# Down projection with hidden activations stationary and weights streamed 512 columns wide, in a transformer layer on eight cores

## The chip, the cores and the metric

One Trainium2 chip, all 8 cores, one launch. The time is the device time of the slowest core in microseconds (us). Each core computes 256 of the 2048 tokens; the cores do not talk to each other. Everything that is said of the profile is of the slowest core of the profiled execution, core 2.

## The reference

One layer. A first sub-layer (Fourier mixing and neighbourhood attention behind one input projection, gated, projected and added to x) is followed by a convolutional feed-forward sub-layer, and a final norm. The change touches only the end:

```python
h2 = rms_norm(x, norm2_g)
up = depthwise_conv_seq(h2 @ w_up, conv_w, conv_b)      # w_up 1024 x 5632
val, gate = jnp.split(up, 2, axis=-1)
x = x + (jax.nn.silu(gate) * val) @ w_down              # w_down 2816 x 1024
return rms_norm(x, final_g)                             # over the 1024 channels of a token
```

x is (1, 2048, 1024) float32, so a core ends with 256 tokens of 1024 channels.

## The kernel before

Activations lie with channels on the 128 partitions and the core's tokens along the free axis (256 own tokens, or 258 with one neighbour on each side for the convolution). TensorE runs one long hand-written list of matrix products, and the other engines feed it.

**Weights** come in units of 512 KB (128 x 1024 float32), in the order gate, q, u, fa, v, k, nb, out, up (44 units), down (22 units). Every product is made of three matmuls on a split operand: a head (the value rounded to the type that TensorE takes in one pass) and a tail (the rest), as head x head, head x tail, tail x head (SPLIT). A unit s passes four stations, each a ring of three places (RAW = RING = 3): the DMA queue of SyncE loads it into w_raw (load_unit, L459) once the tail of unit s - 3 is made; ScalarE writes its head (head, L1026) once TensorE is done with unit s - 3; GpSimd subtracts to get the tail (w_tails, L527), but VectorE does that for the very last unit (L574); TensorE then uses it.

**Up units** take 24 matmuls of 258 columns each (L1333). Per pair of units, VectorE scales by the norm (up_scaled, L953) and does the outer taps of the convolution (L959, L960), ScalarE the centre tap (L1287) and silu (L1294), and the product becomes the hidden tile hid, head and tail, one per down unit (L966, L970, L1298). These use PSUM banks 4 to 7, the up units banks 0 to 3.

**Down units** (L1661): the unit is the stationary operand, 128 x 128 at a time, and 256 columns of hid stream past it. A unit feeds 8 output tiles m of 128 channels x 256 tokens, which share banks 0 to 3 in pairs, so 8 x 3 = 24 matmuls. Units 0 to 18 go unit by unit over all eight tiles. The last three units, all resident by then, go pair of tiles by pair of tiles, so that the pairs finish one after the other (y_mm).

**The end.** For each tile VectorE adds the residual x2 (L1000), ScalarE squares (L1320), VectorE adds up the squares of the first six tiles (L994). The sum over channels crosses partitions, so TensorE makes it with a matrix of ones (L1649). Then VectorE and ScalarE compute the reciprocal root with one Newton step (norm, L582 to L588, root L1030), VectorE puts it on a diagonal (L1010), TensorE spreads it over the partitions (L1674), ScalarE has multiplied y by the final gain meanwhile (L1323), VectorE multiplies pair by pair (L1017), and SyncE stores each pair of tiles, 256 KB (L518). The kernel ends when all stores have landed.

## Time and profile before

| what | us |
|---|---|
| median of the runs shown (518.34, 519.48) | 518.91 |
| the profiled execution's own time | 517.83 |
| its span on the slowest core (core 2) | 516.0 |
| spans of the eight cores | 507.4 to 516.0 |
| TensorE busy in the span | 476.8 (92%) |
| VectorE, ScalarE, GpSimd busy | 277.5, 276.9, 280.1 (54% each) |

Times in the profile count from the first instruction of the core. "PE" is TensorE's matmul side, PEld its weight loads, DVE VectorE, ACT ScalarE, POOL GpSimd, SPq the DMA queue of SyncE. The mean duration of one matmul in a group is a latency, from its start to its end; as matmuls are pipelined, their pace is the busy time over the count. Busy share is no measure of what bounds a stage: the chain of waits is.

### The profile page before, as it was taken

The numbers are of one execution on the slowest core, as the hardware profiler recorded it, in microseconds if no ns is written. First come the engines' busy times: TensorE is split into PE (matmuls) and PEld (weight loads), VectorE is DVE, ScalarE is ACT, GpSimd is POOL, SyncE is SP. The second block draws the span as 40 slices with busy tenths as digits, with TensorE's granted clock in tenths as the row PEclk, the third lists the DMA queues.
The fourth block names the chain that finished last, engine by engine and source line by source line (L and its number), as shares of the span: only waits on it lengthen the run. The fifth ranks groups of instructions, "written<-read, shape, count | busy, mean of one in ns | idle before, by whom it ended". The sixth has DMA issues, their size and how long they took to land.

```text
span 516.0 us, 8976 instructions; the slowest of 8 cores (507.4 to 516.0 us)
## 1 busy us (share of the span) xinstructions
PE 476.8 (92%) x3540; PEld 455.8 (88%) x3540; DVE 277.5 (54%) x609; ACT 276.9 (54%) x475; POOL 280.1 (54%) x136
## 2 busy tenths in 40 slices
PE   3977999999895999998998999999999999999993
PEld 2867999999894999996888998899999999999993
DVE  0678556965878952236784525655555555500025
ACT  4756288436573321226783565766665676533443
POOL 0006446733165231427432677788887988699840
PEclk9989799999987999999999999999999999999997
DMA  8988983217224112104452444466565555556522
GB/s 217 268 289 272 257 281 129 81 61 261 83 83 163 41 42 83 41 2 123 108 175 83 164 164 164 130 196 187 182 184 184 184 186 180 185 182 203 194 79 81
DMA packets 24233, 79.59 MB, mean 154 GB/s; under 512 B 2912, under 2 KB 6400, under 8 KB 23808
## 3 DMA queue, kind: packets, MB, share of 16 engines
q1 hardware_dynamic: 24192, 79.02, 48.9%
q8 instruction: 28, 0.46, 0.3%
q14 instruction: 13, 0.11, 0.1%
HBM read 77.96 MB, written 1.05 MB: 153 GB/s over the span
## 4 chain that ended last, share of the span: by engine, by line
PE 73%; DVE 10%; DMA 4%; ACT 4%; issue 3%; SPq 2%; POOL 2%; DVEq 0%; ACTq 0%
PE psum L1333 50%; PE psum L1661 10%; PE psum L1387 5%; DMA w_early<-in_weights 3%; PE psum L1561 3%; PE psum L1357 2%; ACT w L1026 2%; POOL w L527 2%; DVE at_f L747 2%; PE psum L1551 1%; DMA w_raw<-in_weights 1%; SPq L486 1%; DVE ho L741 1%; SPq L459 1%; DVE comb L649 1%
## 5 line engine op out<-in xcount | busy, mean ns | idle before, releaser
L527 POOL TENSOR_TENSOR w<-w_raw,w 128x1024 fp32r<-128x1024 f32 x106 | 254.6, 2410 | 198.0 <-ACT w L1026 197.8
L1026 ACT ACTIVATE w<-w_raw 128x1024 fp32r<-128x1024 f32 x107 | 113.1, 1059 | 112.2 <-PE psum L1333 60.8
L1333 PE MATMUL psum<-h,w 128*128 128x258 f32 x1056 | 127.1, 282 | 1.2 <-POOL w L527 1.2
L1333 PEld LDWEIGHTS psum<-h,w 128*128 128x128 f32 x1056 | 126.7, 189 | 1.5 <-POOL w L527 1.4
L1333 PE MATMUL psum<-hc,w 128*128 128x258 f32 (+1 forms) x696 | 93.4, 293 | 3.5 <-POOL w L527 3.2
L1333 PEld LDWEIGHTS psum<-hc,w 128*128 128x128 f32 x696 | 89.7, 197 | 5.6 <-DVE gates L607 3.4
L1661 PE MATMUL psum<-hid,w 128*128 128x256 f32 x528 | 60.9, 277 | 1.3 <-POOL w L527 0.7
L1661 PEld LDWEIGHTS psum<-hid,w 128*128 128x128 f32 x528 | 60.2, 188 | 1.9 <-POOL w L527 1.1
L953 DVE TENSOR_TENSOR upf<-psum,rstd 128x258 f32<-128x258 f32 x44 | 18.7, 426 | 48.2 <-PE psum L1333 48.2
L1333 PE MATMUL psum<-ho,w 128*128 128x480 f32 x192 | 42.7, 378 | 0.0
L1333 PEld LDWEIGHTS psum<-ho,w 128*128 128x128 f32 x192 | 35.4, 188 | 5.0
L1387 PE MATMUL psum<-tab,comb 128*128 128x130 f32 x256 | 29.8, 275 | 0.3 <-DVE comb L649 0.3
L1387 PEld LDWEIGHTS psum<-tab,comb 128*128 128x128 f32 x256 | 29.2, 191 | 0.5 <-DVE comb L649 0.5
L574 DVE TENSOR_TENSOR w<-w_raw,w 128x1024 fp32r<-128x1024 f32 x1 | 1.2, 1225 | 48.0 <-ACT w L1026 48.0
L1287 ACT ACTIVATE psum<-upf,late 128x256 f32<-128x256 f32 x44 | 24.3, 552 | 4.6 <-DVE upf L953 4.6
L536 POOL TENSOR_TENSOR bias<-bias,late 128x440 f32<-128x440 f32 x16 | 18.0, 1133 | 12.2 <-DMA bias<-in_bias 12.2
L1333 PE MATMUL psum<-at,w 128*128 128x258 f32 x192 | 23.6, 283 | 0.0
L1333 PEld LDWEIGHTS psum<-at,w 128*128 128x128 f32 x192 | 23.3, 189 | 0.0
L1357 PE MATMUL psum<-xg,w_raw 128*128 128x258 f32 x48 | 14.7, 472 | 8.5 <-DMA w_raw<-in_weights 7.7
L960 DVE SCALAR_TENSOR_TENSOR psum<-upf,late,psum 128x256 f32<-128x256 f32 x44 | 21.6, 490 | 1.6
L959 DVE SCALAR_TENSOR_TENSOR psum<-upf,late,psum 128x256 f32<-128x256 f32 x44 | 21.1, 480 | 1.7 <-ACT psum L1287 1.4
L1038 ACT ACTIVATE late<-st 128x1024 f32<-128x1024 f32 x16 | 16.9, 1058 | 8.3 <-DMA st<-in_x_all 5.9
(181 smaller groups left out, 585.3 us busy)
## 6 DMA issues: line engine op xcount, KB each, us to landing
w_raw<-in_weights SPq DMA_DIRECT2D x110, 512.0 KB, 4.4
st<-in_x_all SPq DMA_DIRECT2D x16, 512.0 KB, 11.7
bias<-in_bias SPq DMA_DIRECT2D x16, 220.0 KB, 2.7
w_early<-in_weights SPq DMA_DIRECT2D x4, 512.0 KB, 18.3
comb<-in_x_outer SPq DMA_DIRECT2D x1, 1920.0 KB, 9.2
tab<-in_tab SPq DMA_DIRECT2D x1, 1040.0 KB, 9.8
gates<-in_x_own SPq DMA_DIRECT2D x4, 258.0 KB, 8.0
x<-in_x_own SPq DMA_DIRECT2D x1, 1032.0 KB, 5.5
```

The lines of the kernel that those rows point to most:

```text
L527: G.tensor_tensor(place(s, 1), source(s), f32(place(s, 0)), ALU.subtract).then_inc(w_tail, 1)
L536: G.tensor_tensor(bias[:, n % 4], bias[:, n % 4], mask[:, n // 2 % HALVES], ALU.add).then_inc(bias_ready, 1)
L953: V.tensor_tensor(upf[:, j % 2, r], ps[:, tile_bank("up", i), 0:HALO], rstd2[:, :], ALU.mult).then_inc(up_f, 1)
L959: after(V.scalar_tensor_tensor(c, upf[:, j % 2, r, 0:OWN], conv[:, t, 0:1], c, ALU.mult, ALU.add))
L960: V.scalar_tensor_tensor(c, upf[:, j % 2, r, 2:2 + OWN], conv[:, t, 2:3], c, ALU.mult, ALU.add).then_inc(conv_done, 1)
L1026: nc.scalar.activation(place(s, 0), source(s), ACT.Copy).then_inc(w_head, 1)
L1038: nc.scalar.activation(spare, st[:, i % 2, part], ACT.Square, accum_out=norm_small[:, 0, part:part + 1]).then_inc(sq_done, 1)
L1287: nc.scalar.activation(taps(j, r), upf[:, j % 2, r, 1:1 + OWN], ACT.Identity, scale=conv[:, t, 1:2], bias=conv[:, t, 3:4]).then_inc(centre ...
L1333: last = mm(dst, left(x, k), right(z, k), start=start and n == 0 and (x, z) == SPLIT[0], stop=stop and n == len(ks) - 1 and (x, z) == SPLI ...
L1357: last = mm(dst, source(s)[:, k], xg[:, k], start=k == 0, stop=k == KD - 1)
L1387: ins = mm(ps[:, bank, r * HALF_K:(r + 1) * HALF_K], comb[:, n % TAKEN, 2 * cs + r, m * P:(m + 1) * P], position_table(tab)[:, n, 2 * cs + r],
L1661: last = mm(dst, left(x, m), hid[:, z, k], start=k == 0 and m % 2 == 0 and (x, z) == SPLIT[0], stop=k == FK - 1 and (x, z) == SPLIT[-1], s ...
```

## The change

The roles of the operands in the down projection are exchanged. The stationary operand is now 128 tokens of a hidden tile, and 512 columns (channels) of the weight unit stream past it. The output of the projection has tokens on the partitions: four tiles b of 128 tokens x 512 channels, one PSUM bank each, b = 2 j + h for the 128 tokens j and the half h of the channels. A unit is 4 x 3 = 12 matmuls. The residual x2 is not added by VectorE afterwards: before the first down unit TensorE writes it, transposed against the identity, into the four banks (16 transposes of 128 x 128), and the products accumulate on top. The last three units go bank by bank.

With tokens on the partitions, the squares of a token lie along the free axis: ScalarE squares a bank and sums in one instruction, the five small steps per 128 tokens (VectorE, ScalarE's root among them) give the reciprocal root as one number per partition, and no matmul is needed in the norm. The gain is a 128 x 1024 tile (512 KB) that is loaded ahead of up unit 2's weights, and multiplied by -0.5 by VectorE. The first half of each row block is multiplied by the gain on VectorE, scaled by ScalarE and stored from ScalarE's DMA queue; the second half is scaled and gained in one VectorE instruction and stored from SyncE's. The output leaves as (2, 128, 1024) instead of (8, 128, 256). The vecs tile is 8 columns (32 bytes a partition) shorter, and so all tiles allocated behind it start 32 bytes earlier.

```diff
             return ps[:, 4 + 2 * (j % 2) + r, 0:OWN]
-        def down_out(m):
-            return ps[:, m // 2, m % 2 * OWN:(m % 2 + 1) * OWN]
+        def down_out(b):
+            return ps[:, b, 0:BANK]
+        def half_row(t, b):
+            return t[:, b % 2 * BANK:(b % 2 + 1) * BANK]
         def halo_out(part, r):
...
             sp.dma_start(x2.rearrange("p k t -> p (k t)"), a["x_own"]).then_inc(xr_in, 16)
             for s in range(FIRST["nb"] + 2 * RAW, UNITS):
                 load_unit(s)
-            for p in range(KD // 2):
-                sp.wait_ge(y_scaled, p + 1)
-                sp.dma_start(out[2 * p:2 * p + 2].rearrange("m p t -> p m t"), y[:, 2 * p:2 * p + 2]).then_inc(stored, 16)
-            sp.wait_ge(stored, 16 * KD // 2)
+                if s == FIRST["up"] + 1:
+                    sp.wait_ge(unit_done, FIRST["out"])
+                    sp.dma_start(gain[:, :], a["gain"]).then_inc(gain_in, 16)
+            for j in range(TOKEN_TILES):
+                sp.wait_ge(y_second, j + 1)
+                sp.dma_start(half_row(out[j], 1), half_row(y[:, j], 1)).then_inc(stored, 16)
+            sp.wait_ge(stored, 16 * 2 * TOKEN_TILES)
         @block.gpsimd
         def _(pool):
...
             hidden_tail(FK - 1)
             w_tails(UNITS - 1)
-            def add_square(m):
-                if m:
-                    dve.wait_ge(sq_done, SQ_Y + m + 1)
-                    if m > 1:
-                        dve.wait_ge(y_added, m - 1)
-                    V.tensor_tensor(sq_y[:, :], sq_y[:, :], sq2[:, m % 2, 0:OWN], ALU.add).then_inc(y_added, 1)
-            for m in range(KD):
-                dve.wait_ge(y_mm, m // 2 * 2 + 2)
-                V.tensor_tensor(y[:, m], down_out(m), x2[:, m, 1:1 + OWN],
-                                ALU.add).then_inc(y_done, 1)
-                if m % 2 and m < KD - 1:
-                    for i in (m - 1, m):
-                        add_square(i)
-            dve.wait_ge(sum_mm, 4)
-            mean, root, t, r = (norm_small[:, j, 0:OWN // P] for j in range(1, 5))
-            norm(N_Y, ps[:, 4:4 + OWN // P, 0], mean, root, t, r)
-            for j in range(OWN // P):
-                V.tensor_scalar(rstd_diag[:, j], ident[:, :], r[:, j:j + 1], None, ALU.mult).then_inc(diag_done, 1)
-            dve.wait_ge(sum_mm, 5)
-            rstd_f = ps[:, 6, 0:OWN]
-            rstd_f = bass.AP(rstd_f.tensor, rstd_f.offset, [rstd_f.ap[0], [0, 2], [1, OWN]])
-            for p in range(KD // 2):
-                pair = y[:, 2 * p:2 * p + 2]
-                dve.wait_ge(y_gained, 2 * p + 2)
-                V.tensor_tensor(pair, pair, rstd_f, ALU.mult).then_inc(y_scaled, 1)
+            dve.wait_ge(gain_in, 16)
+            V.tensor_scalar(gain[:, :], gain[:, :], -0.5, None, ALU.mult).then_inc(gain_halved, 1)
+            dve.wait_ge(gain_halved, 1)
+            for j in range(TOKEN_TILES):
+                first, mean, root, t, r = (norm_small[:, i, j:j + 1] for i in range(1, 6))
+                dve.wait_ge(sq_done, SQ_Y + 2 * j + 1)
+                after(V.tensor_scalar(first, norm_small[:, 0, 2 * j:2 * j + 1], 1.0 / D, EPS, ALU.mult, ALU.add))
+                V.tensor_tensor(half_row(y[:, j], 0), down_out(2 * j), half_row(gain, 0), ALU.mult).then_inc(y_gained, 1)
+                dve.wait_ge(sq_done, SQ_Y + 2 * j + 2)
+                V.tensor_scalar(mean, norm_small[:, 0, 2 * j + 1:2 * j + 2], 1.0 / D, first, ALU.mult, ALU.add).then_inc(mean_done, 1)
+                dve.wait_ge(root_done, N_Y + j + 1)
+                after(V.reciprocal(root, root))
+                after(V.scalar_tensor_tensor(t, root, mean, root, ALU.mult, ALU.mult))
+                V.tensor_scalar(r, t, 3.0, root, ALU.subtract, ALU.mult).then_inc(norm_done, 1)
+                dve.wait_ge(norm_done, norms.index(N_Y + j) + 1)
+                V.scalar_tensor_tensor(half_row(y[:, j], 1), down_out(2 * j + 1), r, half_row(gain, 1), ALU.mult,
+                                       ALU.mult).then_inc(y_second, 1)
         @block.scalar
         def _(act):
...
                     head(FIRST["down"] + k + RING)
             nc.scalar.activation(stat[:, 0, 0:1], ones[:, 0:1], ACT.Sqrt)
-            for m in range(KD):
-                act.wait_ge(y_done, m + 1)
-                if m >= 3:
-                    act.wait_ge(y_added, m - 2)
-                nc.scalar.activation(sq2[:, m % 2, 0:OWN] if m else sq_y[:, :], y[:, m], ACT.Square).then_inc(sq_done, 1)
-            square_root(N_Y, norm_small[:, 2, 0:OWN // P], norm_small[:, 1, 0:OWN // P])
-            for m in range(KD):
-                nc.scalar.activation(y[:, m], y[:, m], ACT.Copy, scale=gf[:, m:m + 1]).then_inc(y_gained, 1)
+            def output_square(b):
+                act.wait_ge(y_mm, b + 1)
+                if b:
+                    act.wait_ge(sq_done, SQ_Y + b)
+                nc.scalar.activation(square_room[:, :], down_out(b), ACT.Square,
+                                     accum_out=norm_small[:, 0, b:b + 1]).then_inc(sq_done, 1)
+            def output_root(j):
+                square_root(N_Y + j, norm_small[:, 3, j:j + 1], norm_small[:, 2, j:j + 1])
+            def output_scale(j):
+                first = half_row(y[:, j], 0)
+                act.wait_ge(y_gained, j + 1)
+                act.wait_ge(norm_done, norms.index(N_Y + j) + 1)
+                nc.scalar.activation(first, first, ACT.Copy, scale=norm_small[:, 5, j:j + 1]).then_inc(y_first, 1)
+                act.wait_ge(y_first, j + 1)
+                nc.scalar.dma_start(half_row(out[j], 0), first).then_inc(stored, 16)
+            output_square(0)
+            output_square(1)
+            output_root(0)
+            output_square(2)
+            output_scale(0)
+            output_square(3)
+            output_root(1)
+            output_scale(1)
         @block.tensor
         def _(pe):
...
                 last.then_inc(unit_done, 1)
             pe.wait_ge(mean_done, N_X2 + 1)
-            steps = [(k, range(KD)) for k in range(FK - RING)]
-            pairs = [range(2 * p, 2 * p + 2) for p in range(KD // 2)]
-            steps += [(k, pair) for pair in pairs for k in range(FK - RING, FK)]
-            def sum_squares(squares, start, stop):
-                for j in range(OWN // P):
-                    ins = mm(ps[:, 4 + j, 0:1], squares[:, j * P:(j + 1) * P], ones[:, 0:1], start=start, stop=stop)
-                return ins
-            for k, tiles in steps:
-                left = unit(FIRST["down"] + k)
+            for b in range(2 * TOKEN_TILES):
+                j, h = divmod(b, 2)
+                pe.wait_ge(up_f, 2 * FK - 4 + b + 1)
+                for i in range(KD // 2):
+                    mm(ps[:, b, i * P:(i + 1) * P], x2[:, KD // 2 * h + i, 1 + j * P:1 + (j + 1) * P], ident[:, :],
+                       start=i == 0, stop=False, is_transpose=True, skip_group_check=True)
+            banks = range(2 * TOKEN_TILES)
+            steps = [(k, banks) for k in range(FK - RING)]
+            steps += [(k, (b,)) for b in banks for k in range(FK - RING, FK)]
+            def rows(s, part, b):
+                return w[:, s % RING, part, KD // 2 * (b % 2):KD // 2 * (b % 2 + 1)].rearrange("p k c -> p (k c)")
+            for k, some in steps:
+                s = FIRST["down"] + k
+                wait_tail(pe, s)
                 pe.wait_ge(hid_tail, k + 1)
-                for m in tiles:
-                    if k == 0 and m % 2 == 0:
-                        pe.wait_ge(up_f, 2 * FK - 4 + m // 2 + 1)
-                    dst = down_out(m)
+                for b in some:
+                    j = b // 2
                     for x, z in SPLIT:
-                        last = mm(dst, left(x, m), hid[:, z, k], start=k == 0 and m % 2 == 0 and (x, z) == SPLIT[0],
+                        last = mm(down_out(b), hid[:, z, k, j * P:(j + 1) * P], rows(s, x, b), start=False,
                                   stop=k == FK - 1 and (x, z) == SPLIT[-1], skip_group_check=True)
                     if k == FK - 1:
                         last.then_inc(y_mm, 1)
                 if k < FK - RING:
                     last.then_inc(unit_done, 1)
-            pe.wait_ge(y_added, KD - 3)
-            sum_squares(sq_y, True, False)
-            for m in pairs[-1]:
-                pe.wait_ge(sq_done, SQ_Y + m + 1)
-                last = sum_squares(sq2[:, m % 2], False, m == KD - 1)
-            last.then_inc(sum_mm, 1)
-            pe.wait_ge(diag_done, OWN // P)
-            mm(ps[:, 6, 0:OWN], ones[:, :], rstd_diag.rearrange("p j t -> p (j t)"), start=True, stop=True).then_inc(sum_mm, 1)
 def tile_units(w):
```

## Rows read from the trace of the kernel before

**Rows 1.** Page: TensorE's busy time and instructions; its granted clock in 40 slices.

```profile
PE 476.8 (92%) x3540; PEld 455.8 (88%) x3540; DVE 277.5 (54%) x609; ACT 276.9 (54%) x475; POOL 280.1 (54%) x136
...
PEclk9989799999987999999999999999999999999997
```

**Rows 2.** Chain of waits, 420 to 516 us: start us, us, what.

```profile
449.90 2.40 POOL w L527
...
452.35 43.82 PE psum L1661 x384
...
496.25 1.07 ACT w L1026
...
498.62 7.09 PE psum L1661 x60
...
505.73 0.43 DVE y L1000
```

**Rows 3.** Timeline of the end: start us, us, engine, line, out<-in, count.

```profile
507.75 0.16 DVE L582 TENSOR_SCALAR norm_small<-psum 128x2 f32<-128x2 f32 x1 [1.26 <-PE psum L1649]
...
508.18 0.17 DVE L584 RECIPROCAL norm_small<-norm_small 128x2 f32<-128x2 f32 x1 [0.27 <-ACT norm_small L1030]
508.38 0.16 DVE L585 TENSOR_TENSOR norm_small<-norm_small 128x2 f32<-128x2 f32 x1
...
510.44 2.48 DVE L1017 TENSOR_TENSOR y<-y,psum 128x512 f32<-128x512 f32 x4 [0.79 <-PE psum L1674]
511.15 2.17 SPq L518 DMA_DIRECT2D out_y<-y  x4
```

**Rows 4.** Timeline where the up units end and the down units start.

```profile
443.56 8.34 PE L1661 MATMUL psum<-hid,w 128*128 128x256 f32 x72
443.76 0.43 DVE L953 TENSOR_TENSOR upf<-psum,rstd 128x258 f32<-128x258 f32 x1 [1.21 <-PE psum L1333]
```

**Rows 5.** Timeline of TensorE's transposes ahead of attention (ten from start to start).

```profile
229.58 1.04 PE L1509 MATMUL psum<-ident,vT 128*110 128x128 f32 x8
...
230.67 1.04 PE L1509 MATMUL psum<-ident,vT 128*110 128x128 f32 x8
```

**Rows 6.** TensorE's timelines: 256 columns, 480 columns, and 256 of plain float32.

```profile
455.75 41.08 PE L1661 MATMUL psum<-hid,w 128*128 128x256 f32 x361
...
200.22 5.34 PE L1333 MATMUL psum<-ho,w 128*128 128x480 f32 x24
205.40 3.04 PE L1333 MATMUL psum<-hc,w 128*128 128x256 f32 x24
...
253.33 1.89 PE L1561 MATMUL psum<-pT,v 110*128 110x256 f32 x8
```

**Rows 7.** Timeline of ScalarE in the down stage: heads of two weight units.

```profile
474.49 1.06 ACT L1026 ACTIVATE w<-w_raw 128x1024 fp32r<-128x1024 f32 x1 [1.66 <-PE psum L1661]
...
477.21 1.06 ACT L1026 ACTIVATE w<-w_raw 128x1024 fp32r<-128x1024 f32 x1 [1.66 <-PE psum L1661]
```

**Rows 8.** Weight loads issued from 440 to 500 us.

```profile
DMA to landing us min/median/max: 3.1/3.4/4.7
```

**Rows 9.** Answers by line: ns min/median/max of one, first and last start us.

```profile
L1275 ACT ACTIVATE sq<-psum x8: 377/378/379, 292.0 to 314.7; 128x258 f32<-128x258 f32 x8
...
L959 DVE SCALAR_TENSOR_TENSOR psum<-upf,late,psum x3: 479/479/489, 441.2 to 446.6; 128x256 f32<-128x256 f32 x3
...
L1000 DVE TENSOR_TENSOR y<-psum,x x8: 412/418/427, 499.6 to 506.1; 128x256 f32<-128x256 f32 x8
...
L1017 DVE TENSOR_TENSOR y<-y,psum x4: 678/678/686, 510.4 to 512.2; 128x512 f32<-128x512 f32 x4
```

**Rows 10.** Timeline of ScalarE: a square that also sums along the row.

```profile
44.89 1.06 ACT L1038 ACTIVATE late<-st 128x1024 f32<-128x1024 f32 x1
45.86 0.19 ACT L1038 ACTIVATION_READ_ACCUMULATOR late<-st 128x1 f32 x1
```

**Rows 11.** The output stores of SyncE's queue.

```profile
DMA to landing us min/median/max: 2.2/2.4/2.7
```

More of the change, by code:

```diff
@@ L84 @@
 DFT_TILES = 2 * KD
+TOKEN_TILES = OWN // P
 WHOLE = 7
@@ L132, in encoder @@
         ones = alloc(whole, "ones", [P, P])
-        vecs = alloc(whole, "vecs", [P, 5 * KD])
+        vecs = alloc(whole, "vecs", [P, 4 * KD])
         late = alloc(whole, "late", [P, 2 * FK * 4 + HALVES * KEYS])
@@ L148, in encoder @@
         spare = late[:, 0:D]
-        g1, g2, gf = (vecs[:, i * KD:(i + 1) * KD] for i in range(3))
-        b_gate = vecs[:, 3 * KD:5 * KD]
+        g1, g2 = (vecs[:, i * KD:(i + 1) * KD] for i in range(2))
+        b_gate = vecs[:, 2 * KD:4 * KD]
         gate = gates[:, 0:2 * KD * HALO].rearrange("p (m t) -> p m t", t=HALO)
@@ L207, in encoder @@
             x2 = alloc(ctx, "x2", [P, KD, HALO])
-            y = alloc(ctx, "y", [P, KD, OWN])
+            y = alloc(ctx, "y", [P, TOKEN_TILES, D])
             sq2 = alloc(ctx, "sq2", [P, 2, HALO])
@@ L213, in encoder @@
             rstd2 = alloc(ctx, "rstd2", [P, HALO])
-            sq_y = alloc(ctx, "sq_y", [P, OWN])
-            rstd_diag = alloc(ctx, "rstd_diag", [P, OWN // P, P])
+            gain = alloc(ctx, "gain", [P, D])
+            square_room = alloc(ctx, "square_room", [P, BANK])
         const_in, tab_in, xo_in, xr_in, stored = (
@@ L224, in encoder @@
         w_tail, w_tail_dve = sem("w_tail"), sem("w_tail_dve")
-        dve_step = sem("dve_step")
+        dve_step, norm_done = sem("dve_step"), sem("norm_done")
         filled = sem("filled")
@@ L255, in encoder @@
             sem(s) for s in ("up_f", "centred", "conv_done", "silu_done", "prod_done", "hid_head", "hid_tail"))
-        y_mm, y_done, y_gained, y_scaled = sem("y_mm"), sem("y_done"), sem("y_gained"), sem("y_scaled")
-        y_added, diag_done = sem("y_added"), sem("diag_done")
+        gain_in, gain_halved, y_mm, y_gained = sem("gain_in"), sem("gain_halved"), sem("y_mm"), sem("y_gained")
+        y_first, y_second = sem("y_first"), sem("y_second")
         SQ_OUTER = 1 + FOLD * NT
@@ L264, in encoder @@
         N_OWN, N_TILE, N_OUTER, N_X2, N_Y = 0, 1, 5, 6, 7
+        norms = (N_OWN, N_OUTER, N_X2, N_Y, N_Y + 1)
         V_CUTS, K_CUTS = 10, 3
@@ L587, in norm @@
                 after(V.tensor_scalar(t, t, -0.5, 1.5, ALU.mult, ALU.add))
-                after(V.tensor_tensor(dst, dst, t, ALU.mult))
+                V.tensor_tensor(dst, dst, t, ALU.mult).then_inc(norm_done, 1)
+                dve.wait_ge(norm_done, norms.index(event) + 1)
             V.memset(ones[:, :], 1.0).then_inc(filled, 1)
@@ L1758 @@
         "x_all": xs[mirrored].reshape(NT, P, FOLD * D),
-        "vecs": np.concatenate([t.reshape(-1, P).T for t in (norm1_g[0], norm2_g[0], final_g, b_gate[0])], axis=1),
+        "vecs": np.concatenate([t.reshape(-1, P).T for t in (norm1_g[0], norm2_g[0], b_gate[0])], axis=1),
+        "gain": np.tile(final_g.reshape(1, D), (P, 1)),
         "conv": taps.reshape(4, 2 * FK, P).transpose(2, 1, 0).reshape(P, -1),
@@ L1804 @@
     args = {name: nc.dram_tensor(f"in_{name}", t.shape, F32, kind="ExternalInput").ap() for name, t in maps[0].items()}
-    out = nc.dram_tensor("out_y", (KD, P, OWN), F32, kind="ExternalOutput").ap()
+    out = nc.dram_tensor("out_y", (TOKEN_TILES, P, D), F32, kind="ExternalOutput").ap()
     encoder(nc, args, out)
@@ L1808 @@
     r = _run(nc, arrays, core_ids=list(range(CORES)))
-    y = [np.asarray(r.results[c]["out_y"]).reshape(D, OWN).T for c in range(CORES)]
+    y = [np.asarray(r.results[c]["out_y"]).reshape(OWN, D) for c in range(CORES)]
     return np.concatenate(y, axis=0).reshape(x.shape)
```

## The prediction

> **What bounds the kernel now.** I read the page first. TensorE is busy for 476.8 of 516.0 us and its granted clock stands at full speed (2.4 GHz) in every slice from the middle to the last one [rows 1], so the time is TensorE's list of matmuls plus what stands before and behind it. Then the chain of waits, which says where other engines get onto the path. From 452.35 us on it is the down projection's matmuls, with a hole from 496.16 (where the first 384 end) to 498.62 in which the last unit's head (1.07 us) and tail are made; TensorE fills 12 matmuls of it. The last 60 end at 505.71, and everything after that is the final norm and the stores [rows 2]. Third, the timeline of the end: 507.75 to 510.44 us is a chain of small steps on four engines, then four 512-element multiplies one behind the other, and a last store; 516.0 less 505.71 gives 10.3 us in which TensorE does next to nothing [rows 3]. The change touches two stretches: the down stage (443.56 to 505.71, 62.15 us) and this end (10.3 us).
>
> **The down stage: pace of the matmuls.** Columns streamed stay the same: 528 x 256 = 264 x 512. What can change is the time per column. Now 361 matmuls of 256 columns take 41.08 us end to end, 113.3 ns each (41.08 less one latency of 0.28, over 360) where 256 columns at 2.4 GHz are 106.7 ns, so 6.6 ns are over [rows 6]. No row shows 512 columns of this type. The bounds: (a) plain float32 streams 256 columns in two passes, which is 512 column times; eight of them are in 1.89 us, less 0.38 for the drain of the last, over 7: 216 ns [rows 6]. (b) If the 6.6 ns are a fixed price per matmul, 213.3 + 6.6 = 220 ns. (c) If they grow with the columns, 226.7. (d) The 480-column matmuls stand 24 in 5.18 us (from 200.22 to the next group's 205.40), 215.8 ns, 15.8 over their 200; per column that makes 230 ns for 512 [rows 6]. I take 223, the middle of 216 and 230, with both ends in the range. The nearest row in width is (d), the nearest in operands and place is (b), and they pull to opposite sides.
>
> **The seeds.** 16 transposes at 109 ns (ten take 1.09 us from start to start) are 1.74 us of new work on TensorE [rows 5]. They lie on the path, ahead of the first down unit. Bank 3 has to wait until VectorE has read the last up unit, at 443.76 + 0.43 = 444.19, but twelve transposes from 443.56 on last until 444.87, so this wait costs nothing [rows 4]. Part of the 1.74 comes back: now the down units start at 443.56, three of them would be through at 443.56 + 3 x 2.72 = 451.72, and TensorE sits until 452.35, because ScalarE gets to the fourth unit's head only behind the last hidden tiles and GpSimd's tail is done at 452.30 [rows 2, 4]. With seeds the fourth unit is needed at 443.56 + 1.74 + 3 x 2.68 = 453.3, so this stall of 0.6 us is gone. The next tails follow at 454.7 and about 457.2, needed at 456.0 and 458.7. The price if that cover failed is what it is now, 0.6 us.
>
> **Sum to the last matmul.** Unit: 12 x 0.223 = 2.68 us. 443.56 + 1.74 + 19 x 2.676 = 496.14, against 496.16 now: even. The hole stays: the last head waits for unit 18 (1.07 us), VectorE's tail follows, 2.46 us to 498.60 as now [rows 2]; bank 0's first six matmuls (1.34 us) lie in it as twelve of half the width do now. Then 30 x 0.223 = 6.69, and 0.17 us of drain (0.28 less 0.11): 505.46, against 505.71. Gain 0.25 us. With 216 ns it is 2.0 us, with 230 a loss of 1.6 (258 matmuls on the path x 7 ns = 1.8).
>
> **The weight ring.** A faster TensorE must still be fed. One place of w_raw turns in landing 3.4 + head 1.06 + tail 2.40 us, 6.9 with the handovers, and serves every third unit, 3 x 2.68 = 8.0 us [rows 2, 7, 8]; with the longest landing of 4.7 it is 8.2, and 1.7 us of slack between tail and use takes that. The spacing of the heads is 2.72 us (474.49 to 477.21), and ScalarE says that TensorE released it [rows 7]. Cost nothing; if every landing were the longest, 0.05 us a unit, which the slack covers.
>
> **The gain tile.** 512 KB on SyncE's queue ahead of up unit 2's weights, queued before all later loads. Its wait has been met long before. A load as large lands in 3.4 us, so weights behind it could be up to 3.4 us late once [rows 8]. A head starts the moment TensorE frees its place, the tail is done 3.5 us later and is used two units (5.4 us) after the head's start; these 1.9 us of slack and the 1.1 by which the ring is faster than TensorE (8.0 less 6.9) cover 3.0 of it. Cost nothing to 0.4 us, I take 0. VectorE's multiply by -0.5 (128 x 1024, under twice L1017's 0.68) runs in the last units, where VectorE has only the last tail to make, and is over before bank 0 is squared. VectorE's norms before this one keep their instructions. Tiles behind vecs move by 32 bytes: no row prices that; I take 0 with 1 us either way.
>
> **The end.** Now, from 505.71 to the last multiply's end at 510.44 + 2.48 = 512.92: 7.21 us [rows 2, 3]. After: the last bank is squared and summed by ScalarE. 258 elements from PSUM take 0.378, 1024 take 1.06, so 512 are 0.59, and the sum is out 0.10 after the instruction (45.86 + 0.19 less 44.89 + 1.06) [rows 9, 10]: 0.71 with the handover. Five small steps: the mean to the reciprocal's start, root within, is 508.18 - 507.75 = 0.43, then three steps of 0.20 each [rows 3]: 1.03. Then one scalar_tensor_tensor of 512: 0.479 at 256, and 512 against 256 costs 0.678 - 0.418 = 0.26 more on VectorE, 0.74 [rows 9]. Together 2.48 us: a gain of 4.7. ScalarE's scale of the first half runs beside it and takes no longer. The earlier banks are 9 x 0.223 = 2.0 us apart, which holds bank 2's square (0.7), the first row block's scale (0.6) and ScalarE's store issue (0.4, as SyncE's): 1.8 with handovers, so bank 3's square, which is queued behind ScalarE's wait for its own scaled half and the store, starts on time with 0.2 us to spare. From the last multiply's end to the end of the span it is 516.0 - 512.92 = 3.1 us: issue, a landing of 2.4, and the closing [rows 3, 11]. I keep it: last stores of 256 KB each are in flight together before and after. ScalarE's queue has issued nothing here, so a store from it has no row: from 0.4 us better (no issue behind another) to 2.4 us worse (if ScalarE were held until a landing and the last square with it).
>
> **Total.** 0.25 + 4.7 = 4.95 us off a span of 516.0: 511.05, or 512.9 with the profiled execution's own 517.83. That execution stands 1.1 us under the median of 518.91, from which the same step leads to 514.0. I predict 513.5, 1.0% below the median.
>
> **Rivals.** (A) 512 columns hide more. Pace 216: 1.8 us better, 511.7. For it: float32's two passes [rows 6]. The Trainium skill, TensorE: Matmul & The Clock Gate, section "Back-to-back issue gap", gives an isolated gap of N/2.4 + 2.5 ns, an estimate of 215.8 here, and its "LDWEIGHTS" section the load of 128 columns as 128/1.2 = 106.7 ns, as long as a 256-column matmul and half as long as a 512-column one. By that rule the 480-column matmuls should stand at 202.5 ns, and the trace has 215.8, so it is not fully borne out. (B) The overhead grows with the columns. Pace 230: 1.8 us worse, 515.3. For it: the 480-column row, at full clock and uninterrupted. (C) The second queue costs. ScalarE's issue takes longer than the 0.6 us that bank 3's square leaves it, or its stores land later: up to 2.4 us, 515.9. Against it: SyncE's issues follow one another in 0.6 us, paced by VectorE [rows 3]. (D) Slower: the streamed operand is taken at two column times for each column, as plain float32 is (216 ns for 256 columns). Its place is the down stage, its price (2 x 216 - 223) x 258 = 54 us, 567 us. It decides from a mean pace of 242 ns on, where the 4.95 us are used up. Against it: both operands keep the type that makes the 256-column matmuls take 113 ns. (E) The reordering doesn't shorten the end, because the stores' landing and not the norm sets it: then 517 to 519. Against: each of the four multiplies starts when the one before ends, and the stores are issued behind them [rows 3].
>
> **Numbers.** Chances: forecast 0.58, A 0.14, B 0.13, C 0.08, D 0.02, E 0.03, and 0.02 for a gain beyond A that reaches 508.5. The range takes in A, B, C, the 32 bytes and the spread of the runs (518.3 to 519.5): 510.5 to 517.0. What a measurement here can tell from no change is about 2%, which is 508.5 and 529.3. Faster by over 2%: 0.03; slower by over 2%: 0.02; within: 0.95.
>
> **What would show it.** Right: 264 matmuls of 512 columns at 216 to 230 ns; 16 transposes in 1.7 us right behind the last up unit; no stall at the fourth down unit; the hole of some 1.1 us idle before the last unit unchanged; last matmul to last VectorE multiply 2.5 us; the span's end 5.6 us after the last matmul. Wrong: a clock at 1.2 GHz inside the down stage; heads that wait for landings through the whole stage with TensorE behind them; ScalarE's issue of the first store pushing the last square; a down stage that differs from 62 us by over 2.

## The result and the profile after

The changed kernel took 516.77 us in the median of 43 runs, against 518.56 for the kernel before in 42 runs beside them. The ratio is 0.9963, with a 95% interval of 0.9948 to 0.9978: faster by 0.2 to 0.5% (1.9 us by that ratio, 1.8 between the two medians). The forecast was 4.95 us less (1.0%) and a time of 513.5. The time lies inside the range that was given (510.5 to 517.0), the sign is right, and the gain is less than half of the one forecast. (On the chips of the later experiments both kernels took 525 to 537 us, because the granted clock stood at 0.81 there for parts of the earlier stages, in some runs on one die above all; in every core from which a down stage is read below it stood at 1.00, 2.4 GHz, in that stage, and for changed_again, aligned_256, seeds_in_hole and one_queue, where it fell below that in the down stage of some cores, no ratio of whole times is given.)

The page after names the groups that answer to those shown before [rows 1]:

```profile
span 516.1 us, 8434 instructions; the slowest of 8 cores (507.1 to 516.1 us)
...
PE 476.5 (92%) x3278; PEld 443.0 (86%) x3278; DVE 272.1 (53%) x599; ACT 275.6 (53%) x470; POOL 280.0 (54%) x136
...
PEclk9998899999987999999999999999999999999998
...
L1686 PE MATMUL psum<-w,hid 128*128 128x512 f32 x264 | 62.4, 396 | 0.8 <-DVE w L585 0.6
```

TensorE has 262 instructions fewer and is busy for as long as before (476.5 against 476.8 us). The down matmuls alone, with as many columns as before, went from 60.9 us, in the page before

```profile
L1661 PE MATMUL psum<-hid,w 128*128 128x256 f32 x528 | 60.9, 277 | 1.3 <-POOL w L527 0.7
```

to 62.4 us. Their timeline on core 1, the slowest (start, length of the group, count), answers to [rows 2, 4 and 6]:

```profile
445.43 1.91 PE L1667 MATMUL psum<-ident,x 128*128 128x128 f32 x16
447.09 54.15 PE L1686 MATMUL psum<-w,hid 128*128 128x512 f32 x231
501.43 0.97 PE L1686 MATMUL psum<-w,hid 128*128 128x512 f32 x3 [0.19 <-POOL w L538]
503.00 7.26 PE L1686 MATMUL psum<-w,hid 128*128 128x512 f32 x30 [0.61 <-DVE w L585]
```

The reader is to see four things. The 16 transposes take 447.09 - 445.43 = 1.66 us and nothing waits at the fourth unit. The 231 matmuls then run without a gap, at (54.15 - 0.40) / 230 = 233.7 ns; from start to start the trace has a fixed pattern of 231, 231 and 238, 233.3 ns in the mean. The hole before the last unit is as before (unit 18 ends at 500.55, the last 30 start at 503.00). And the stage, from the first transpose to the end of the last matmul at 510.27, is 64.84 us where it was 62.15.

The end on the same core, which answers to [rows 3, 9 and 11]:

```profile
510.30 0.60 ACT L1322 ACTIVATE square_room<-psum 128x512 f32<-128x512 f32 x1 [0.80 <-PE psum L1686]
510.80 0.20 ACT L1322 ACTIVATION_READ_ACCUMULATOR square_room<-psum 128x1 f32 x1
511.02 0.21 DVE L1010 TENSOR_SCALAR norm_small<-norm_small 128x1 f32<-128x1 f32 x1 [1.22 <-ACT square_room L1322]
...
511.51 0.16 DVE L1012 RECIPROCAL norm_small<-norm_small 128x1 f32<-128x1 f32 x1 [0.27 <-ACT norm_small L1031]
...
512.21 0.75 DVE L1017 SCALAR_TENSOR_TENSOR y<-psum,norm_small,gain 128x512 f32<-128x512 f32 x1
512.27 0.72 ACT L1332 ACTIVATE y<-y,norm_small 128x512 f32<-128x512 f32 x1 [0.79 <-DVE norm_small L1015]
513.02 0.36 ACTq L1335 DMA_DIRECT2D out_y<-y  x1
```

From the last matmul to the last multiply it is 512.96 - 510.27 = 2.7 us (7.2 before), and to the end of the span 516.1 - 510.27 = 5.8 (10.3 before). Over the eight cores, read in the same way from the start of the first down matmul and the end of the last, the stage was 61.4 to 62.5 us before, mean 61.8, and is 63.2 after with 1.66 of transposes ahead, 64.85; the end was 10.3 to 11.2, mean 10.65, and is 5.8 to 6.1, mean 5.9. That is +3.0 and -4.75 us, in sum -1.75.

The sum comes out at the measured difference, but one stage that was not meant to change did change. The 480-column matmuls of the attention stage stand in groups of 24 [rows 6]; from the start of such a group to the next it was 5.18 us before, and now it is 207.43 - 202.18 = 5.25:

```profile
202.18 5.42 PE L1354 MATMUL psum<-ho,w 128*128 128x480 f32 x24
207.43 3.05 PE L1354 MATMUL psum<-hc,w 128*128 128x256 f32 x24
```

From start to start that is 215.9 ns a matmul before and 219.0 after, on all eight cores, and the stretch from the first to the last of the 192 went from 61.4 to 62.06 us on every core: +0.7 us on TensorE's path. With it the three parts give -1.1 us, at the edge of the interval of the measured difference (-1.1 to -2.7). What the stages in between add cannot be told: the start of the down stage differs by 9 us among the cores of one execution.

### The profile page after: what moved, and what is told of

The parts are those of the page before. It is cut to its first block, busy times and chain, and to the rows that moved or that the text cites. A ratio compares the mean times of both kernels' runs of the same rounds, so it can differ in the third digit from the quotient of the medians.

```text
span 516.1 us, 8434 instructions; the slowest of 8 cores (507.1 to 516.1 us)
## 1 busy us (share of the span) xinstructions
PE 476.5 (92%) x3278; PEld 443.0 (86%) x3278; DVE 272.1 (53%) x599; ACT 275.6 (53%) x470; POOL 280.0 (54%) x136
## 4 chain that ended last, share of the span: by engine, by line
PE 71%; DVE 10%; DMA 8%; ACT 4%; issue 3%; SPq 2%; POOL 2%; DVEq 0%; ACTq 0%
PE psum L1354 47%; PE psum L1686 12%; PE psum L1408 5%; DMA st<-in_x_all 4%; DMA w_raw<-in_weights 3%; PE psum L1582 3%; ACT w L1027 2%; DVE at_f L759 2%; POOL w L538 1%; PE psum L1572 1%; DVE ho L753 1%; SPq L466 1%; PE psum L1530 1%; DMA bias<-in_bias 1%; SPq L508 1%
## 5 line engine op out<-in xcount | busy, mean ns | idle before, releaser
L1027 ACT ACTIVATE w<-w_raw 128x1024 fp32r<-128x1024 f32 x107 | 113.3, 1060 | 118.2 <-PE psum L1354 65.7
L1686 PE MATMUL psum<-w,hid 128*128 128x512 f32 x264 | 62.4, 396 | 0.8 <-DVE w L585 0.6
L1686 PEld LDWEIGHTS psum<-w,hid 128*128 128x128 f32 x264 | 49.3, 188 | 13.4 <-DVE w L585 1.0
L965 DVE TENSOR_TENSOR upf<-psum,rstd 128x258 f32<-128x258 f32 x44 | 18.7, 426 | 48.5 <-PE psum L1354 48.5
```

The costliest lines, as they stand in the source:

```text
L965: V.tensor_tensor(upf[:, j % 2, r], ps[:, tile_bank("up", i), 0:HALO], rstd2[:, :], ALU.mult).then_inc(up_f, 1)
L1027: nc.scalar.activation(place(s, 0), source(s), ACT.Copy).then_inc(w_head, 1)
L1686: last = mm(down_out(b), hid[:, z, k, j * P:(j + 1) * P], rows(s, x, b), start=False, stop=k == FK - 1 and (x, z) == SPLIT[-1], skip_group ...
```

## Experiments

After the result there were two open questions: why 512 columns take 233 ns, and whether seeds and second queue cost what was forecast. The theories on the pace: the width itself (W), the roles of the operands or the engines that write the weight ring (R), three matmuls in a row into one full bank (B), and later the places of the two operands in memory (P), against the order in which the operands change (Q) or something else in the full kernel (C, the context).

**Matmuls by themselves.** The kernel bench_widths leaves out the layer and runs only groups such as these:

```python
for i in range(48):   # 512 columns, then with a new bank each time
    mm(ps[:, i // 3 % 4, 0:512], stat[:, i % 8], strm[:, i // 2 % 2, 0:512], **flag(i))
for i in range(48):
    mm(ps[:, i % 4], stat[:, i % 8], strm[:, 0, 0:512], start=True, stop=True)
```

> A kernel that leaves out the whole layer and only runs matmuls in groups of 48 on weights from memory: the split type with 128 to 512 columns, then 512 columns with a new bank for each matmul, with one stationary tile throughout, with a 64-column stationary tile, 256 columns into half banks, plain float32 and bf16 at 256 and 512, and last 512 columns while ScalarE and GpSimd write other places of the streamed tile. Theory W (the width itself sets the pace: 512 columns of this type cost more than twice 256): in quiet groups 256 columns at about 113 ns, 480 at 216, 512 at 233. Rival R (the roles or the writers in the full kernel slow it): 512 columns at 216 to 220 ns in the quiet group, and 233 only in the last group with writers. Rival B (three matmuls in a row into one full bank collide): 233 in the plain group and 216 to 220 where each matmul has a new bank.

TensorE's timeline, in which the start of a group less the start of the one before it, over the count, is the pace:

```profile
31.94 5.94 PE L78 MATMUL psum<-strm,stat 128*128 128x256 f32 x48
...
68.80 10.56 PE L88 MATMUL psum<-strm,stat 128*128 128x480 f32 x48
79.20 10.89 PE L90 MATMUL psum<-strm,stat 128*128 128x496 f32 x48
89.92 11.07 PE L92 MATMUL psum<-strm,stat 128*128 128x512 f32 x48
100.83 11.04 PE L94 MATMUL psum<-strm,stat 128*128 128x512 f32 x48
111.71 11.04 PE L96 MATMUL psum<-strm,stat 128*128 128x512 f32 x48
...
139.38 20.89 PE L102 MATMUL psum<-strm,stat 128*128 128x256 f32 x96
160.10 41.36 PE L104 MATMUL psum<-strm,stat 128*128 128x512 f32 x96
...
206.54 10.52 PE L108 MATMUL psum<-half 128*128 128x512 bf16 x48
216.71 11.24 PE L111 MATMUL psum<-strm,stat 128*128 128x512 f32 x48
```

512 columns of the split type settle at 226.7 ns (for L94, (111.71 - 100.83) / 48), 480 take 217. A new bank each time (L94) changes nothing and neither do engines that write the same tile (L111, 226.7 once it has settled): B is out, and R as a collision of writes too. W is half right: the type costs 13 ns over its 213.3 with nothing else running, but not 20. bf16 with 512 columns stands at (10.52 - 0.38) / 47 = 215.7 ns. A plain float32 matmul (L102, L104) appears twice, 96 entries for 48, each at 216 or 429 ns, so it costs four column times for each column.

**Halves, banks in turn, another source.** Three edits of the changed kernel (quiet_stream streams another tile and so leaves the weights out of the product):

```diff
# cols_256
-last = mm(down_out(b), hid[:, z, k, j * P:(j + 1) * P], rows(s, x, b), ...)
+for part in (slice(0, 256), slice(256, 512)):
+    for x, z in SPLIT: last = mm(down_out(b)[:, part], ..., rows(s, x, b)[:, part], ...)
# banks_in_turn
-for b in some:
-    for x, z in SPLIT:
+for x, z in SPLIT:
+    for b in some:
# quiet_stream
-rows(s, x, b)
+h2.rearrange("p z k t -> p (z k t)")[:, x * 2064 + b % 2 * BANK:x * 2064 + (b % 2 + 1) * BANK]
```

> The changed kernel, with each product of 512 columns made as two of 256 into the two halves of the bank, everything else as changed. Theory W: 528 matmuls at 113.3 ns, so 227 for 512 columns instead of 233.3; 516 halves on the path x 3.3 ns = 1.7 us faster than the changed kernel. Rival R (role or place of the operands sets it): 117 ns each and no gain.

> The changed kernel with the four banks inside and the three products of the split outside, so that each matmul of units 0 to 18 goes to another bank than the one before; the last three units still go bank by bank. Theory W: pace stays 233 ns. Rival B: it falls to 216 to 220 ns, the down stage 3 to 4 us shorter.

> The changed kernel with the streamed operand of the down stage read from h2, which nobody writes in that stage, instead of from the weight ring (this leaves the weights out of the product, but not their loading, heads and tails). Theory W: pace stays 233 ns. Rival R in the form of a collision with the writes of ScalarE and GpSimd into the ring: 216 to 220 ns.

The halves came out slower, not faster, in the stage: 64.9 us from first to last down matmul on all cores where the changed kernel has 63.2, a pace of 120.0 ns; in the whole 0.9994 (0.9972 to 1.0015) of the kernel before. So a 256-column matmul takes 113.3 ns in one arrangement and 120.0 in another: the width alone doesn't explain it, and W falls as the whole cause. Banks in turn: 63.2 us, as changed. Another source: 62.6 us, 231 ns, with ScalarE and GpSimd working on the ring as ever. Both B and the collision are refuted in the full kernel too; that another source, at another place, moved the pace by 2 ns pointed to theory P.

**Places.** The shorter vecs tile moved the hidden tiles, which the change made stationary, by 32 bytes against the weight ring. bench_offsets varies both operands' starts, pad_32_bytes gives the 32 bytes back, before_plus_32 moves the kernel before:

```diff
-vecs = alloc(whole, "vecs", [P, 4 * KD])
+vecs_room = alloc(whole, "vecs", [P, 5 * KD])
+vecs = vecs_room[:, 0:4 * KD]
```

> Leaves out the whole layer and runs only matmuls of the split type in groups of 36, in the order of the changed kernel (two with the same streamed tile, then one with another), of 256 and 512 columns, with the start of the streamed and of the stationary operand put 0, 32, 64, 128, 256 and 384 bytes into an aligned tile. Theory P (place: the changed kernel's hidden tiles start 32 bytes off a 64-byte step, because a tile ahead of them got 32 bytes shorter): 512 columns at 226.7 ns with both operands aligned, and 233 with the stationary one at 32 bytes. Rival Q (the order of the operands, two and one, makes 233 by itself): 233 at every offset.

> The changed kernel with the 32 bytes given back behind vecs, so that all tiles behind it lie where they lay before. Theory P: pace of the down stage from 233.3 to 226.7 ns, 258 x 6.6 ns = 1.7 us less there, and the 480-column matmuls back from 225 to 222 ns (192 x 3 ns = 0.6 us); in all 2.3 us faster than the changed kernel. Rival Q: no difference in the down stage.

> The kernel before with 32 bytes more behind vecs, so that all tiles behind it start 32 bytes off a 64-byte step, as in the changed kernel. Theory P: its down stage slows from 113.3 to about 117 to 120 ns a matmul, 2 to 3.5 us. Rival Q: it stays at 113.3.

bench_offsets, with the stationary tile 64 and then 128 bytes on (256 columns), and with the streamed one 0, 32 and 64 bytes on (512 columns):

```profile
52.02 4.25 PE L92 MATMUL psum<-strm,stat 128*128 128x256 f32 x36
56.11 4.43 PE L94 MATMUL psum<-strm,stat 128*128 128x256 f32 x36
...
86.14 8.32 PE L108 MATMUL psum<-strm,stat 128*128 128x512 f32 x36
94.30 8.57 PE L110 MATMUL psum<-strm,stat 128*128 128x512 f32 x36
102.70 8.41 PE L112 MATMUL psum<-strm,stat 128*128 128x512 f32 x36
```

512 columns stood at 226.7 ns wherever both operands lay alike in 256 bytes (0 and 0, 0 and 256, 32 and 32, 384 and 384) and at 228.9 to 233.3 ns where not; 256 columns at 113.3 in one place (stationary tile 64 bytes on) and at 117.8 to 120 elsewhere. In the full kernels, padded and then before with 32 bytes more:

```profile
454.95 53.14 PE L1687 MATMUL psum<-w,hid 128*128 128x512 f32 x231
```

```profile
452.87 54.89 PE L1662 MATMUL psum<-hid,w 128*128 128x256 f32 x462
```

Padding brings 233.3 to 229.0 ns and the stage from 63.2 to 62.1 us on six of the eight cores (two had a stall of over 1 us); the whole is 0.9941 (0.9913 to 0.9969) of the kernel before, an interval that overlaps the changed kernel's own, so the gain is shown in the stage and not in the whole. The 32 bytes slow the kernel before from 113.3 to 118.3 ns (the row gives (54.89 - 0.28) / 461 = 118.5 with its start), its stage from 61.8 to 63.96 us, and the whole by 1.0030 (1.0004 to 1.0057). Q falls: the place counts, in both kernels. The 480-column matmuls of the attention stage follow the 32 bytes too: at full clock their groups stand at 215.9 ns in the kernel before and in the padded one, at 219.0 in the changed one and in each variant of it that is not padded, and at 218 in before_plus_32. So the 32 bytes cost the changed kernel 192 x 3.1 ns = 0.6 us there.

**The exact loops at the exact addresses.** A first try at equal places, aligned_256 (128 bytes ahead of the hidden tiles on top of the padding), was made on wrong sums: each tile takes a multiple of 32 bytes, and with that the distance of the hidden tiles from the weight ring, taken in 256 bytes, is 192 before, 160 in the changed kernel, 192 padded, 224 in before_plus_32, and was 64, not 0, in aligned_256. (It is the start of hid less that of the ring throughout: streamed less stationary in the kernel before, stationary less streamed in the changed one. So the 64 bytes at which 256 columns were fast in bench_offsets are 192 in the sense of the kernel before.) The expectations of aligned_256 and bench_places count 64 bytes too few.

> The changed kernel with the 32 bytes given back and 128 bytes put ahead of the hidden tiles, so that stationary and streamed tile start at the same place in 256 bytes. Theory P: 226.7 ns for 512 columns, as in the quiet groups with equal places, 258 x 6.6 ns = 1.7 us less than changed_again in the down stage, and 0.6 us from the 480-column matmuls. Rival Q: 229 or more, as with the 32 bytes alone.

> Leaves out the whole layer: weight ring and hidden tiles at the addresses of the full kernel, nothing else running, and three units' worth of matmuls in the exact loops of the down stage before (72 of 256 columns) and after (36 of 512), with the hidden tiles put at 0, 32, ... 224 bytes into a 256-byte step; the changed order also with the stationary tile held for two matmuls and the streamed one changed. The kernel before has them at 128, the changed one at 96. Theory P (places alone): the groups give back the full kernels' paces, 113.3 ns at 128 in the order before, 233.3 at 96 in the changed one, 229 at 128, 233.3 at 0; some place may give 226.7 or less. Rival C (context: engines that write the ring, state left by what ran before): the groups give other numbers than the full kernel at the same place, for instance 226.7 at 0.

```profile
143.97 8.55 PE L135 MATMUL psum<-w,room 128*128 128x512 f32 x36
152.37 8.40 PE L140 MATMUL psum<-w,room 128*128 128x512 f32 x36
160.60 8.56 PE L145 MATMUL psum<-w,room 128*128 128x512 f32 x36
169.00 8.33 PE L150 MATMUL psum<-w,room 128*128 128x512 f32 x36
177.17 8.55 PE L155 MATMUL psum<-w,room 128*128 128x512 f32 x36
```

These are distances 160 (L135), 192 (L140) and, in the other order of the split, 0 (L150): 8.40, 8.23 and 8.17 us from start to start for 36, so 233.3, 228.6 and 226.9 ns. L120, distance 64, has 233.3. At 160 the single intervals repeat 231, 231, 238, the pattern of the full changed kernel. With true distances the full kernels gave 233.3 (changed, 160), 229.0 (padded, 192) and 233.3 (aligned_256, 64, on its cores at full clock). Which operand of the split is held for two matmuls makes no difference. The order before, 256 columns, was 118.3 at distance 224, as before_plus_32 has it; but 117.8 at 192, where the kernel before has 113.3. It was 120.0 at 96, which is where the streamed operand of cols_256 lies from its stationary one, and cols_256 has 120.0: the place accounts for the slow halves too.

hid_at_0 puts the distance to a true 0 (the padding, and 64 bytes ahead of hid), beside the changed kernel:

> The changed kernel with the hidden tiles truly at the same place in 256 bytes as the weight ring (distance 0; it is 160 in the changed kernel, 192 in pad_32_bytes, and was 64 in aligned_256, not 0). Theory P (places alone): 226.7 ns, the down stage 61.4 us from first to last matmul instead of 63.2, 1.7 us, and with the 32 bytes given back to the tiles of the attention stage 0.3 to 0.6 us more: 0.4% faster than changed_third. Rival C (context): 229 to 233 ns.

> The changed kernel again as partner on this chip, if it is a calmer one. 233.3 ns a matmul in the down stage; 0.4% faster than the kernel before.

```profile
454.73 1.91 PE L1669 MATMUL psum<-ident,x 128*128 128x128 f32 x16
456.39 52.64 PE L1688 MATMUL psum<-w,hid 128*128 128x512 f32 x231
```

227.0 ns ((52.64 - 0.39) / 230 = 227.2) and a stage of 61.5 us on all eight cores, against 63.2 in its partner: P predicted this number, and for the changed kernel the context theory is refuted. The whole times could not tell the two apart: hid_at_0 0.9828 (0.9692 to 0.9963) and changed_third 0.9972 (0.9939 to 1.0006) of the kernel before. So both were timed once more (the stage was 61.5 us again on seven cores; one had a stall of 0.9):

> The kernel of hid_at_0 once more, since its first times spread over 12 us: down stage 61.5 us as there, 1.6 us less than changed_fourth; in all 0.7 to 0.8% faster than the kernel before.

> The changed kernel once more as partner: 0.3 to 0.4% faster than the kernel before.

0.9930 (0.9900 to 0.9960) and 0.9945 (0.9904 to 0.9987). Both beat the kernel before; that hid_at_0 is the faster one is shown by its stage (1.65 us), not by the whole time, whose intervals overlap.

> Leaves out the layer; the loops of the up units (258 columns, eight streamed tiles a unit) at distances 32, 64, 96 and 192 with the kernel's row of 1032 bytes, then with rows of 1280, 1056 and 1152 bytes, and 256 columns with rows of 1280. Theory P: with the row of 1032 bytes every tile lies elsewhere and the mean is 120 ns as in the full kernel; with rows of 1280 bytes all lie alike, and some distance gives 114 to 118. Rival: 258 columns cost 120 at every place.

The up units' 258 columns took 118.7 to 121 ns at every distance and row length, so nothing is to be had there: its rival holds. But 256 columns in their loop took 120.0 ns at distances 0 and 96 (L163 and L168, 8.64 us for 72) and at 192

```profile
213.14 8.33 PE L173 MATMUL psum<-room,w 128*128 128x256 f32 x72
```

(8.33 - 0.28) / 71 = 113.4 ns, the kernel before's pace at the kernel before's distance.

**Seeds.** no_seeds leaves out the residual: the 16 transposes are taken out, the waits for the four banks stay ahead.

> The changed kernel without the 16 transposes that write the residual into the banks (the residual is left out). The down stage should start 1.75 us earlier in relation to the last up unit, and the end of the last matmul come earlier by 1.75 us less whatever stall at the fourth down unit comes back (up to 0.6 us): 1.2 to 1.75 us.

```profile
439.78 9.98 PE L1354 MATMUL psum<-h,w 128*128 128x258 f32 x82
449.80 0.43 DVE L965 TENSOR_TENSOR upf<-psum,rstd 128x258 f32<-128x258 f32 x1 [1.20 <-PE psum L1354]
450.59 54.15 PE L1683 MATMUL psum<-w,hid 128*128 128x512 f32 x231 [0.83 <-POOL w L538]
```

The stage from first to last down matmul is 63.2 us as with seeds. No stall came back at the fourth unit, but one of 0.83 us ahead of the first, on all eight cores. The likely cause, argued from the kernel's list and not shown by an edit, is that without transposes nothing fills the wait for bank 3's last reader, VectorE's L965, which ends at 450.23. (The row names GpSimd's tail because that ended last; by the ring's order it is the next unit's.) From the end of the last up matmul to the end of the last down matmul it took 64.00 us and 64.69 with seeds: leaving them out gained 0.7 us, less than the 1.2 expected.

Nor is there a stall at the fourth unit on seven of the eight cores of the kernel before. On core 2 ScalarE's third head waited for a late landing and began 1.45 us behind the first down matmul (443.56); on core 4, as on most of the others, TensorE released it and it began 0.26 behind (440.66):

```profile
445.00 1.06 ACT L1026 ACTIVATE w<-w_raw 128x1024 fp32r<-128x1024 f32 x1 [2.24 <-DMA w_raw<-in_weights]
```

```profile
440.66 19.56 PE L1661 MATMUL psum<-hid,w 128*128 128x256 f32 x171
440.92 1.07 ACT L1026 ACTIVATE w<-w_raw 128x1024 fp32r<-128x1024 f32 x1 [1.06 <-PE psum L1333]
```

> The kernel of aligned_256 with only bank 0 seeded ahead of the down units; the residual of banks 1 to 3 is added by 12 plain float32 matmuls against the identity in the hole ahead of the last unit, after bank 0's sixth matmul. 12 x 109 ns = 1.3 us leave the path and fill the hole, which has 1.1 us of idle: 1.1 us faster than aligned_256, if no stall comes back at the fourth down unit (up to 0.6 us).

```profile
502.06 0.96 PE L1691 MATMUL psum<-w,hid 128*128 128x512 f32 x3 [0.20 <-POOL w L540]
502.86 2.84 PE L1667 MATMUL psum<-ident,x 128*128 128x128 f32 x24
505.46 7.25 PE L1691 MATMUL psum<-w,hid 128*128 128x512 f32 x30
```

The edit moves three of the four `seed(b)` calls behind bank 0's sixth matmul, without the transpose mode, so that they add. The 12 matmuls appear as 24 entries and take 505.46 - 502.86 = 2.6 us, not 1.3: a plain float32 matmul is two entries, a transpose one. From the first seed to the last matmul it was 65.8 us on core 5, against 64.9 in aligned_256: the hole is filled and 0.9 us lost. The expectation failed on the price of the instruction.

**The second queue.** one_queue takes the stores of the first halves back to SyncE:

```diff
-nc.scalar.dma_start(half_row(out[j], 0), first).then_inc(stored, 16)
+sp.wait_ge(y_first, j + 1)
+sp.dma_start(half_row(out[j], 0), half_row(y[:, j], 0)).then_inc(stored, 16)
```

> The changed kernel with all four stores issued by SyncE. If the second queue saves only issue time, the span's end moves by no more than 0.4 us; if a first use of ScalarE's queue costs, it is up to 2 us faster; if two queues land faster, slower by up to 1 us.

```profile
515.15 0.33 SPq L529 DMA_DIRECT2D out_y<-y  x1
515.52 0.43 SPq L531 DMA_DIRECT2D out_y<-y  x1
```

From the last matmul's end to the end of the span it took 5.8 to 6.3 us on the eight cores (5.8 to 6.2 with two queues in its partner changed_again, median 5.9 in both): the second queue neither gains nor costs anything that the profile shows.

> The changed kernel itself, as the partner of the other kernels of this call on the same chip. Down stage at 233.3 ns a matmul; against the kernel before 0.4% faster, as on the other chip.

On its four cores at full clock the stage was 63.2 us, 233.4 ns a matmul; whether the whole was 0.4% faster is not shown.

## Why the prediction was wrong

**The pace of the matmuls: the step that failed.** "I take 223, the middle of 216 and 230, with both ends in the range." It was 233.3 ns, above the upper end. 258 matmuls x 10.3 ns are 2.7 us of the 3.2 us by which these two stretches fell short (4.95 less 1.75). Another 0.3 is the kernel before: its down stage was read on core 2 (62.15 us), and the mean of the cores is 61.8. Three things were wrong with the 223. The lower half of the bounds was not open in any place tried: alone and in the best one 512 columns of this type take 226.7 ns, so rival A (216) had no case. The bounds were made from rows in one arrangement each, as if the overhead belonged to the width, as a fixed price or per column; in fact it also depends on where the two operands lie. The kernel before happened to run at the fastest pace seen for 256 columns (113.3, of 113.3 to 120), and the changed one at nearly the slowest for 512 (233.3, of 226.7 to 234.3). And the 32 bytes, named as a term with "no row prices that; I take 0 with 1 us either way", cost 258 x 4.3 ns = 1.1 us in the down stage and 0.6 in the attention stage, 1.7 in all. That the time still fell inside the range is in part luck: the range was drawn for a pace up to 230 and a smaller price of the place.

**The rule behind rival A.** The Trainium skill, TensorE: Matmul & The Clock Gate, section "Back-to-back issue gap", gives an isolated gap of N/2.4 + 2.5 ns, an estimate of 215.8 for 512 columns. The bf16 group agrees with 215.7 ns; the split type does not, 226.7 at best in quiet and 233.3 in the kernel.

**Plain float32 was misread.** The prediction took eight entries of L1561 for eight matmuls [rows 6]. They are four, in two entries each, as bench_widths shows. Bound (a) rested on this row. Rival D, too, would have cost more than its 54 us (2 x 429 ns a matmul), and did not occur.

**The seeds** were forecast at 1.74 us and took 1.66. There is no stall at the fourth unit, but not for the reason given. The prediction read the stall as ScalarE coming late behind the hidden tiles and the seeds as its cover; seven cores of the kernel before have none without seeds, nor has no_seeds, and on core 2 a late landing had pushed the third head back by 1.2 us. The 0.6 us that the seeds were to give back were an event of one core in one execution. **The hole** stayed (2.45 us). **The weight ring** held: SyncE's loads landed early enough that TensorE, not a landing, released the heads through the stage, here on core 1:

```profile
ACT w L1027 <- PE psum L1686: 32.0, 19, 1.7
```

(the waits from 445 to 503 us: total, times, longest). On none of the eight cores did a head of this stage wait for a landing, where in the kernel before 5 to 16 a core did (its stage took 61.4 us on three cores, and the mean of 61.8 holds short stalls on the other five). But the ring had an easier load than forecast, since units took 2.80 us and not 2.68. **The gain tile** took 6.2 us to land and nothing waited for it or behind it.

**The end** was the bulk of the gain and came close to what was worked out: forecast 2.48 us to the last multiply and 5.6 to the end of the span, measured 2.7 and 5.8 on core 1, 4.75 us less than before in the mean of the cores (forecast 4.7). Rivals C and E did not occur; bank 3's square was not held up (it started 0.03 us behind its matmul).

**The numbers.** Rival B, the nearest to what happened, had 0.13 and its price at 515.3; with 233.3 ns in place of 230 it would have stood at 516.1. "Within 2%" had 0.95, and the result is there.

## What to carry to other kernels

Where a change swaps operands or widens a matmul, the gain is in what stands around the matmuls (here the norm across partitions, 4.75 us), and the stream itself should be priced at the type's own measured pace for that width, not at columns over clock. Any change of a tile's size moves all tiles behind it: here 32 bytes were worth 1.1 us in one stage and 0.6 in another, so compare the two operands' distances before comparing kernels. A small run of the loop found the good place for 512 columns; for 256 it missed one (117.8 ns against 113.3), so the full kernel has the last word. And read a stall on all cores before a change is credited with removing it. A norm whose sum runs along the free axis is worth having at the end of a kernel, where nothing hides the small steps.

## What the runs showed that was not expected

- Matmuls of the split type settle, from start to start, on steady paces that depend on the distance of the two operands in 256 bytes (counted as above): 512 columns at 226.7 ns (distance 0), 228.9 (192), 232 to 234 elsewhere; 256 columns at 113.3 (192, in two kernels), or 117 to 120; 480 columns at 215.9 in the kernel before and 219.0 with 32 bytes less ahead of the tiles. A mechanism for this was not found, and one thing stays open: at distance 192 the loop before gave 117.8 ns in bench_places and 113.3 in the full kernel and in bench_up_places.
- A plain float32 matmul is two entries in the trace, each at two cycles a column (216 ns for 256 columns); a float32 transpose is one entry at 109 ns for 128.
- Two queues for the last four stores of 256 KB ended no earlier than one (5.9 us from the last matmul in both).
